# Root mean squares of the input: from bf16 products on the matrix engine to sums on VectorE, and a later start of the key weights

## The chip, the cores and the metric

The kernel runs on the 8 cores of one Trainium2 chip. Each core runs the same program on its own data and exchanges nothing with the others, and the time is that of the slowest core, in device microseconds. A core has a matrix engine (TensorE, PE in the rows; its weight loads are PEld), VectorE (DVE), ScalarE (ACT), GpSimd (POOL) and SyncE (SP). DMAs are issued by ACT, POOL and SP, each with a queue of its own, and all run on the core's 16 DMA engines. SBUF is one array called `arena`; the eight PSUM banks, 512 float32 a partition each, are called `bank`.

## The reference, cut to what matters

The layer reads x (4 sequences of 4096 tokens, 2048 channels) and begins with a root-mean-square norm and one wide projection:

```python
def rms_norm(x, g):
    xf = x.astype(jnp.float32)
    y = xf * lax.rsqrt(jnp.mean(xf * xf, axis=-1, keepdims=True) + EPS)
    return y.astype(x.dtype) * g
...
    h = rms_norm(x, g_attn_norm[l])
    proj = h @ w_in[l]
    q_lat, kv_lat, k_rope, fq, fk, fv, f_logit = jnp.split(proj, split_idx, axis=-1)
```

Then come two attention groups of 8 heads each (one with low-rank latents and rotary keys, one with forget gates), their norms, an output projection, a gated feed-forward block and a last norm. The change lies in the first norm and in the loads of the first stage; the rest of the layer is untouched.

## The kernel before

A core handles one sequence's 4096 keys and half of its queries. x arrives transposed (channels on partitions), cut into 8 tiles of 512 tokens, and each tile into 8 pieces of 256 channels (two chunks k of 128 channels x 512 tokens, float32). The norm is not applied to x: VectorE multiplies each chunk by its gain and rounds it to bf16 (`hb(t)`, L1352), the projections run on that, and each result is multiplied by the token's factor 1/rms when it leaves its PSUM bank. Two forms of this factor are kept: `rb(t)` (128 x 512, the factor along the free axis and equal on all partitions, for results with tokens along the free axis: keys and latents) and `rnat` (128 x 4 a tile, tokens on partitions, for the values).

The factor is made in these steps. ScalarE squares a piece to bf16 (`sq`, two buffers). The matrix engine multiplies the two chunks of squares by a bf16 matrix of ones and adds up all 16 products of a tile in bank 7 ("psq", L898). ScalarE takes Ln and Exp of the bank into `rb(t)` (signals "rbcln", "rbc"). "nat" then makes `rnat`: four float32 products of `rb(t)`'s 128-token blocks with a unit column (L906), copied out of their bank by VectorE.

The order of the work is written by `input_schedule`: a list of steps, which every engine's program walks through, doing its own part of each step and waiting on the others' signals. The kinds that matter here: "vec" (one piece: gains on VectorE, squares on ScalarE, which then asks for the piece three further on, L1162), "psq", "nat", "kl" (48 products of 128x512 that give the key-value latent and the rotary key), "K" (16 products: one FoX head's keys; `key(t, h)`), "kln" (the latent's norm), "V" (48 products of 128x344: one block of 128 tokens of values and gate logits), "ask" (pieces 0 to 2 of the next tile). Tile 0 goes through "vec", "psq" and head 0's keys piece by piece, then heads 1 to 7; tile 1 takes five heads piece by piece. From tile 2 on, the pieces of tile t+1 are woven into the steps of tile t. After tile 7 come a "seam" (forget gates), the last keys, a "chain" of cumulative sums, and the queries.

Seven banks go round among the results; a new result waits until its bank's last one was read. Keys leave through four buffers (`kst`), which SyncE stores to DRAM in the order of the steps; VectorE waits for the store of four keys ago. Before the "kl" step VectorE needs a tile's rotary tables (`cs`), which SyncE loads when it reaches that step.

Loads at the start: ScalarE's queue asks for x, three pieces ahead. GpSimd's queue loads the weights, cast from float32 to bf16 on the way: head 0's key weights `w_fk` at once; heads 1 to 7 and the latent weights `w_kl` behind them when piece 4 of x has landed (L1618); the value weights `w_vf` when piece 14 has. SyncE loads the positions and small constants when piece 3 has landed (L1761), and after that its stores.

## Time and profile before

| | us |
|---|---|
| runs shown | 3691.42 and 4338.34, median 4014.88 |
| profiled execution, time | 3694.34 |
| its span on the slowest core (core 3) | 3692.6 |
| spans of the eight cores | 3677.2 to 3692.6 |
| matrix engine busy | 3589.9 (97%) |
| VectorE busy | 1055.4 (29%) |

The two runs are far apart. The profiled execution lies next to the first, with all cores at a granted clock of 0.994 to 0.996 of TensorE's full one, so it is the execution that the rows of this document tell of. The time is 1.7 us more than the span of its slowest core. In the page's 40 slices (92.3 us each) the matrix engine is at 6 tenths in the first slice and at 9 or more in nearly all the others. Input stage: the first 680 us or so; attention and the rest follow.

### The profile page before, as it was taken

The page shows a single profiled execution, that of the slowest core. Times are in us where ns is not written, and L with a number is a line of the kernel's source. Part 1 is how long each engine was busy: PE and PEld are TensorE (multiplying, and loading weights), DVE is VectorE, ACT ScalarE, POOL GpSimd, SP SyncE. Part 2 cuts the span into 40 slices and gives each one's busy share as a digit, 9 for nine tenths or more (in the row PEclk, how much of TensorE's full clock was granted, in tenths as well). Part 3 has the DMA queues.
Part 4 walks back from the last instruction along what each step waited for, and adds up shares of the span by engine and source line. Part 5 has one row for each costly group of instructions (what it writes and reads, how often), then busy time and mean ns, then how long its engine had stood idle before and what let it go on. Part 6 is the DMA issues. An engine that isn't in the chain of part 4 may idle for free.

```text
span 3692.6 us, 55209 instructions; the slowest of 8 cores (3677.2 to 3692.6 us)
## 1 busy us (share of the span) xinstructions
PE 3589.9 (97%) x21221; PEld 1850.4 (50%) x21221; DVE 1055.4 (29%) x2455; ACT 1037.1 (28%) x1633; POOL 188.2 (5%) x343
## 2 busy tenths in 40 slices
PE   6999999999989999999999999999999999999999
PEld 2555555565655666654444444444444444444444
DVE  3333223466655444435511001000003100100003
ACT  2222221578786665633310000000001000000001
POOL 0000001000010000000000000010010000001000
PEclk8999999999999999999999999999999999999999
DMA  9534435354361511167245555556288555446553
GB/s 197 128 99 110 105 88 120 77 105 86 83 148 47 107 42 48 38 173 245 69 69 77 78 75 77 77 88 94 36 148 229 103 77 77 75 74 110 85 79 103
DMA packets 181902, 364.35 MB, mean 99 GB/s; under 512 B 72112, under 2 KB 110000, under 8 KB 171728
## 3 DMA queue, kind: packets, MB, share of 16 engines
q0 software_dynamic: 46560, 177.66, 30.5%
q1 hardware_dynamic: 125872, 149.62, 14.0%
q10 hardware_dynamic: 9216, 33.56, 3.8%
q8 instruction: 176, 2.88, 0.3%
q14 instruction: 78, 0.64, 0.1%
HBM read 455.90 MB, written 73.47 MB: 143 GB/s over the span
## 4 chain that ended last, share of the span: by engine, by line
PE 93%; DMA 3%; DVE 2%; ACT 1%; issue 1%; DVEq 0%; SPq 0%; ACTq 0%; POOLq 0%
PE bank L88 92%; DVE arena L109 1%; DMA arena<-xT 1%; PE bank L91 1%; ACT arena L94 1%; DVE arena L103 0%; DMA arena<-s_ots 0%; DVE arena L100 0%; DMA arena<-x_own 0%; DMA arena<-w_fk 0%; DVE bank L103 0%; DMA s_ktf<-arena 0%; ACT arena L97 0%; DMA s_ots<-arena 0%; ACT L94 0%
## 5 line engine op out<-in xcount | busy, mean ns | idle before, releaser
L88 PE MATMUL bank<-arena 128*128 128x512 bf16 (+4 forms) x20708 | 3570.5, 334 | 87.9 <-DVE arena L106 18.5
L88 PEld LDWEIGHTS bank<-arena 128*128 128x128 bf16 x20708 | 1822.2, 98 | 1818.4 <-issue 146.2
L94 ACT ACTIVATE arena<-bank 128x1024 bf16<-128x1024 f32 (+1 forms) x496 | 392.0, 791 | 1258.7 <-PE bank L88 1257.3
L94 ACT ACTIVATE arena<-arena 128x512 bf16<-128x512 f32 (+6 forms) x266 | 197.2, 744 | 1053.4 <-DVE arena L103 620.3
L94 ACT ACTIVATE arena<-bank,arena 128x512 bf16<-128x512 f32 (+4 forms) x712 | 385.0, 637 | 291.5 <-PE bank L88 255.0
L103 DVE TENSOR_TENSOR arena<-arena,bank 128x512 bf16<-128x512 f32 x176 | 121.1, 688 | 1076.3 <-PE bank L88 1076.3
L103 DVE TENSOR_TENSOR arena<-bank,arena 128x258 f32<-128x258 f32 (+3 forms) x252 | 143.2, 586 | 693.0 <-PE bank L88 636.1
L109 DVE SCALAR_TENSOR_TENSOR arena<-arena 128x128 bf16<-128x128 f32 (+5 forms) x583 | 248.9, 483 | 63.1 <-ACT arena L94 53.7
L109 DVE SCALAR_TENSOR_TENSOR arena<-bank,arena 128x512 f32<-128x512 f32 (+1 forms) x192 | 137.5, 728 | 141.0 <-PE bank L88 120.8
L100 DVE COPY arena<-bank 128x258 f32<-128x258 f32 (+4 forms) x187 | 81.1, 455 | 203.9 <-PE bank L88 152.7
L103 DVE TENSOR_TENSOR bank<-bank,arena 128x512 f32<-128x512 f32 (+3 forms) x256 | 115.8, 493 | 59.2 <-PE bank L88 58.0
L121 POOL DMA_DIRECT2D arena<-w_gate x88 | 46.5, 529 | 899.1 <-PE bank L88 652.8
L106 DVE TENSOR_SCALAR arena<-bank,arena 128x344 bf16<-128x344 f32 x64 | 25.7, 401 | 182.8 <-PE bank L88 171.2
L100 DVE CAST arena<-bank 128x512 bf16<-128x512 f32 x88 | 59.7, 688 | 63.3 <-PE bank L88 63.2
L106 DVE TENSOR_SCALAR arena<-arena 128x512 bf16<-128x512 f32 (+1 forms) x135 | 60.4, 489 | 45.3 <-DMA arena<-xT 44.5
L121 POOL DMA_DIRECT2D arena<-w_up x88 | 46.6, 530 | 489.3 <-PE bank L88 489.3
L121 POOL DMA_DIRECT2D arena<-w_down x88 | 46.6, 540 | 468.8 <-PE bank L88 452.6
L103 DVE TENSOR_TENSOR arena<-arena 128x4 f32<-128x4 f32 (+9 forms) x151 | 56.9, 382 | 35.2 <-ACT arena L94 21.4
L91 PE MATMUL bank<-arena 128*128 128x128 bf16 (+1 forms) x513 | 41.4, 219 | 6.8 <-DVE arena L109 6.2
L91 PEld LDWEIGHTS bank<-arena 128*128 128x128 bf16 (+1 forms) x513 | 32.6, 98 | 15.4 <-issue 9.3
L106 DVE TENSOR_SCALAR arena<-bank 128x512 bf16<-128x512 f32 x32 | 22.0, 691 | 59.9 <-PE bank L88 59.5
L97 ACT COPY arena<-bank 128x1024 bf16<-128x1024 bf16 x32 | 30.6, 1011 | 12.9 <-PE bank L91 12.9
(32 smaller groups left out, 131.7 us busy)
## 6 DMA issues: line engine op xcount, KB each, us to landing
arena<-w_gate POOLq DMA_DIRECT2D x88, 512.0 KB, 6.1
arena<-w_up POOLq DMA_DIRECT2D x88, 512.0 KB, 6.2
arena<-w_down POOLq DMA_DIRECT2D x88, 512.0 KB, 6.5
arena<-xT ACTq DMA_DIRECT2D x64, 512.0 KB, 5.6
arena<-x_own SPq DMA_DIRECT2D x16, 1024.0 KB, 13.8
out<-arena SPq DMA_DIRECT2D x15, 1024.0 KB, 4.1
s_ktf<-arena SPq DMA_DIRECT2D x64, 128.0 KB, 3.6
s_vf<-arena SPq DMA_DIRECT2D x32, 256.0 KB, 2.1
```

The lines of the kernel that those rows point to most:

```text
L88: return self if self.e is None else self.e.matmul(out, lhsT=lhsT, rhs=rhs, start=start, stop=stop)
L91: return self if self.e is None else self.e.transpose(out=out, in_=in_, identity=identity)
L94: return self if self.e is None else self.e.activation(**kw)
L97: return self if self.e is None else self.e.copy(out=out, in_=in_)
L100: return self if self.e is None else self.e.tensor_copy(out=out, in_=in_)
L103: return self if self.e is None else self.e.tensor_tensor(out=out, in0=in0, in1=in1, op=op)
L106: return self if self.e is None else self.e.tensor_scalar(out=out, in0=in0, scalar1=scalar1, scalar2=scalar2, op0=op0, **kw)
L109: return self if self.e is None else self.e.scalar_tensor_tensor(out=out, in0=in0, scalar=scalar, in1=in1, op0=op0, op1=op1, **kw)
L121: return self if self.e is None else self.e.dma_start(out=out, in_=in_)
```

## The change

Three things change.

First, the squares. For tiles 0 and 1 nothing changes. From tile 2 on, the 16 products of ones a tile are gone. VectorE adds the squares up instead, in bank 7, in float32: behind the gains of each piece (from the second on) it adds the two chunks of the piece before (`add_squares`), and behind the last piece a new step "ssq" adds the last two chunks and writes the sum, still apart for each partition, to `rb(t)`. One float32 product of ones with `rb(t)` (128x512) then adds over the partitions. ScalarE's Ln and Exp follow as before. ScalarE's squares now wait for VectorE's sum of two pieces ago rather than for the product.

Second, `rnat`, for all tiles: "nat" leaves the matrix engine and VectorE. SyncE stores one row of `rb(t)` (512 factors) to a DRAM scratch `s_rn`, waits until it has landed, and reads it back with tokens on partitions, one float32 at a time. The bank that "nat" took is free, so the rotation of banks shifts by one.

Third, the order of loads and steps: the key weights of heads 1 to 7 are asked for when piece 6 of x has landed (before: 4), `w_kl` when piece 11 has (before: at once behind the key weights), positions and constants when piece 7 has (before: 3). In tile 7, head 1's keys move ahead of the first block of values, from behind the seam.

```diff
@@ input_schedule
+        out.append(lambda: put("ssq", t=t))
...
     natural(t)
+    key(t, 1)
     val(t, 0)
...
     put("seam")
-    key(t, 1)
@@ pe_program
-                if kind == "psq":
+                if kind == "psq" and t < 2:
...
-                elif kind == "nat":
...
-                    for blk in range(4):
-                        m = pe.matmul(b[:, blk:blk + 1], rb(t)[:, blk * 128:(blk + 1) * 128], identf[:, 0:1], True, True)
+                elif kind == "psq" and d["c"] == 7:
+                    pe.wait_ge(*l_tri.at("tri"))
+                    pe.wait_ge(*dv_in.at(("ssq", t)))
+                    pe.matmul(banks[7], onesf, rb(t), True, True).then_inc(*pe_in.up(("psq", t, 7)))
@@ act_program
-                        ac.wait_ge(*pe_in.at(("psq", (n - 2) // 8, (n - 2) % 8)))
+                        ac.wait_ge(*(pe_in.at(("psq", (n - 2) // 8, (n - 2) % 8)) if n < 18 else dv_in.at(("sum", n - 2))))
...
-                    ac.wait_ge(*dv_in.at(("rnat", t)))
+                    ac.wait_ge(*l_rn.at(("rnat", t)))
@@ dve_program
+            def add_squares(n):
...
+                if c == 0:
+                    dv.wait_ge(*ac_in.at(("rbcln", t - 1)))
+                    dv.tensor_tensor(banks[7], s[:, 0], s[:, 1], ALU.add).then_inc(*dv_in.up(("sum", n)))
+                else:
...
+                    dv.tensor_tensor(banks[7], banks[7], s[:, 0], ALU.add).then_inc(*dv_in.up())
+                    dv.wait_ge(*dv_in.now())
+                    if c < 7:
+                        dv.tensor_tensor(banks[7], banks[7], s[:, 1], ALU.add).then_inc(*dv_in.up(("sum", n)))
+                    else:
+                        dv.tensor_tensor(rb(t), banks[7], s[:, 1], ALU.add).then_inc(*dv_in.up(("sum", n), ("ssq", t)))
@@ pool_program
-            po.wait_ge(*l_x[4 % 3].at(4))
+            po.wait_ge(*l_x[6 % 3].at(6))
             for h in range(1, 8):
                 po.dma_start(wfk[:, h], w_fk[h]).then_inc(*l_wfk[h].landed("w"))
+            po.wait_ge(*l_x[11 % 3].at(11))
@@ sp_program
-            sp.wait_ge(*l_x[3 % 3].at(3))
+            sp.wait_ge(*l_x[7 % 3].at(7))
...
+                elif kind == "nat":
+                    sp.wait_ge(*ac_in.at(("rbc", t)))
+                    sp.dma_start(RN[t:t + 1, :], rb(t)[0:1, :]).then_inc(*l_rn.landed(("store", t)))
+                    sp.wait_ge(*l_rn.at(("store", t)))
+                    sp.dma_start(rnat[:, t], RN[t].rearrange("(b p) -> p b", p=128), allow_slow_non_contiguous=True).then_inc(*l_rn.landed(("rnat", t)))
```

How the steps move is seen in the engines' orders. The first place is the matrix engine's order over one tile of the middle (tile 2 with the pieces of tile 3; 128x344 are values, 128x1 is "nat"). Before:

```order
L88 MATMUL bank<-arena 128x1 x4
L88 MATMUL bank<-arena 128x512 x104
L88 MATMUL bank<-arena 128x344 x48
L88 MATMUL bank<-arena 128x512 x2
L88 MATMUL bank<-arena 128x344 x96
L88 MATMUL bank<-arena 128x512 x2
L88 MATMUL bank<-arena 128x344 x48
L88 MATMUL bank<-arena 128x512 x86
```

And now, from the values of tiles 0 and 1 on:

```order
L88 MATMUL bank<-arena 128x512 x2
L88 MATMUL bank<-arena 128x344 x336
L88 MATMUL bank<-arena 128x512 x179
L88 MATMUL bank<-arena 128x344 x192
L88 MATMUL bank<-arena 128x512 x81
```

A tile has 179 products of 128x512 (48 of the latent, 128 of the keys, 2 of the latent's norm, 1 of ones in float32) and its 192 of the values stand together; "nat" and the products of squares between them are gone.

The second place is VectorE's order at the end of a tile (the last two blocks of values: 128x344 and 128x8 are their parts; 128x512 TENSOR_SCALAR x2 are a piece's gains; the next tile's latent begins with COPY). Before:

```order
L106 TENSOR_SCALAR arena<-bank,arena 128x344
L106 TENSOR_SCALAR arena<-bank,arena 128x8
L106 TENSOR_SCALAR arena<-arena 128x512 x2
L100 COPY arena<-bank 128x512 x2
L103 TENSOR_TENSOR arena<-bank,arena 64x512 x2
```

And now:

```order
L106 TENSOR_SCALAR arena<-arena 128x512 x2
L103 TENSOR_TENSOR bank<-bank,arena 128x512 x2
L106 TENSOR_SCALAR arena<-bank,arena 128x344
L106 TENSOR_SCALAR arena<-bank,arena 128x8
L103 TENSOR_TENSOR bank<-bank,arena 128x512
L103 TENSOR_TENSOR arena<-bank,arena 128x512
L100 COPY arena<-bank 128x512 x2
```

The last piece's gains now stand ahead of the tile's last block of values, with two additions behind them, and the two additions of "ssq" stand between that block and the latent.

The third place is SyncE's order at the start, behind the constants (s_ktf are stores of keys, s_rope stores of the rotary tables). Before:

```order
L121 DMA arena<-c_ones 128x128
L121 DMA s_ktf<-arena 128x512 [waits dv_in] x5
L121 DMA s_rope<-arena 32x1024 [waits ac_in]
L121 DMA s_rope<-arena 32x1024 x3
L121 DMA s_rope<-arena 32x1024 [waits dv_in]
```

And now:

```order
L121 DMA arena<-c_ones 128x128
L121 DMA s_ktf<-arena 128x512 [waits dv_in] x2
L121 DMA s_rn<-arena 1x512 [waits ac_in]
L121 DMA arena<-s_rn 128x4x1 [waits l_rn]
L121 DMA s_ktf<-arena 128x512 [waits dv_in] x3
L121 DMA s_rope<-arena 32x1024 [waits ac_in]
```

Tile 0's store of factors and the wait for its landing now stand between the second and the third store of keys.

## Rows read from the trace of the kernel before

**Rows 1.** the page's engine row: busy us, share, instructions.

```profile
PE 3589.9 (97%) x21221; PEld 1850.4 (50%) x21221; DVE 1055.4 (29%) x2455; ACT 1037.1 (28%) x1633; POOL 188.2 (5%) x343
```

**Rows 2.** waits of the matrix engine, whole run: us, times, longest.

```profile
PE bank L88 <- DVE arena L106: 18.5, 5, 7.1
PE bank L88 <- ACT arena L94: 18.0, 33, 3.6
PE bank L88 <- DMA arena<-w_fk: 15.1, 1, 15.1
```

**Rows 3.** the same view, 114 to 700 us, all its rows.

```profile
PE bank L88 <- ACT arena L94: 5.4, 2, 3.6
PE bank L88 <- DVE arena L103: 1.0, 1, 1.0
```

**Rows 4.** stretches: us, busy us (count) by engine, PEclk, DMA share, GB/s.

```profile
0.00:15.00 15.00, 0.00 (x0) 0.00 (x0) 2.05 (x8) 3.40 (x3) 0.88 (x5) 1.00 0.81 176
15.00:39.00 24.00, 10.65 (x28) 3.32 (x28) 4.79 (x11) 5.63 (x6) 5.84 (x11) 0.74 0.94 195
39.00:67.00 28.00, 27.75 (x123) 12.77 (x124) 16.13 (x23) 6.57 (x7) 0.00 (x0) 0.92 1.00 176
67.00:81.00 14.00, 8.72 (x39) 3.55 (x37) 4.20 (x9) 4.00 (x4) 0.00 (x0) 1.00 1.02 288
81.00:110.00 29.00, 28.98 (x131) 13.14 (x130) 6.03 (x13) 7.07 (x8) 2.16 (x4) 0.94 0.91 163
110.00:114.00 4.00, 0.39 (x4) 0.33 (x4) 1.89 (x3) 0.83 (x2) 0.00 (x0) 0.74 1.02 182
114.00:134.00 20.00, 19.98 (x82) 8.50 (x83) 9.39 (x15) 2.90 (x5) 0.00 (x0) 0.88 0.37 101
```

**Rows 5.** the same view: one tile of the middle; keys alone.

```profile
200.00:270.00 70.00, 70.00 (x392) 38.39 (x391) 22.56 (x44) 16.00 (x22) 0.00 (x0) 1.00 0.37 97
602.00:612.00 10.00, 10.00 (x48) 4.50 (x47) 5.59 (x22) 0.44 (x1) 0.00 (x0) 1.00 0.94 131
```

**Rows 6.** matrix engine by shape, 0-700 us: count | busy, mean ns

```profile
L88 PE MATMUL bank<-arena 128*128 128x1 f32 x64 | 7.6, 240 | 0.0
...
L88 PE MATMUL bank<-arena 128*128 128x256 f32 x4 | 1.0, 379 | 0.0
```

**Rows 7.** timeline of the matrix engine around one "nat".

```profile
45.06 2.05 PE L88 MATMUL bank<-arena 128*128 128x512 bf16 x13
```

**Rows 8.** VectorE by shape, whole run: adding into a PSUM bank.

```profile
L103 DVE TENSOR_TENSOR bank<-bank,arena 128x512 f32<-128x512 f32 x64 | 42.8, 695 | 45.5 <-PE bank L88 44.5
```

**Rows 9.** the chain that ended last, start: start us, us, what.

```profile
21.63 16.89 DMA arena<-xT
...
60.88 7.60 DMA arena<-xT
...
69.76 10.28 DMA arena<-xT
...
99.45 12.17 DMA s_ktf<-arena
```

**Rows 10.** DMA issues, 0 to 130 us: count, KB each, median us to landing.

```profile
arena<-xT ACTq DMA_DIRECT2D x16, 512.0 KB, 8.7
arena<-w_vf POOLq DMA_DIRECT2D x4, 1032.0 KB, 21.4
...
s_ktf<-arena SPq DMA_DIRECT2D x16, 128.0 KB, 11.9
...
arena<-c_ones SPq DMA_DIRECT2D x1, 64.0 KB, 30.1
```

**Rows 11.** loads of x, 0 to 130 us: time to landing.

```profile
DMA to landing us min/median/max: 4.0/8.7/16.9
```

**Rows 12.** the same view of w_vf: issues, and time to landing.

```profile
L121 POOL DMA_DIRECT2D arena<-w_vf x4: 538/553/576, 85.9 to 87.5; - x4
...
DMA to landing us min/median/max: 11.2/21.4/30.2
```

**Rows 13.** timeline, VectorE after the rotary tables: start, us, count [idle].

```profile
119.42 1.41 DVE L103 TENSOR_TENSOR arena<-bank,arena 64x512 f32<-64x512 f32 x2 [5.75 <-DMA arena<-s_rope]
...
128.44 1.28 DVE L103 TENSOR_TENSOR arena<-bank,arena 128x512 bf16<-128x512 f32 x2
```

**Rows 14.** timeline, the seam after tile 7's last values.

```profile
590.36 0.98 ACT L94 ACTIVATE arena<-bank,arena 128x344 bf16<-128x344 f32 x2 [6.02 <-PE bank L88]
...
591.10 0.54 POOL L121 DMA_DIRECT2D arena<-w_ql  x1 [503.09 <-PE bank L88]
...
592.70 1.02 ACT L94 ACTIVATE arena<-arena 128x256 f32<-128x256 f32 x2 [1.36 <-DVE arena L106]
```

**Rows 15.** DMA issues, 134 to 590 us.

```profile
s_ktf<-arena SPq DMA_DIRECT2D x41, 128.0 KB, 3.3
...
s_cq<-s_rope SPq DMA_DIRECT2D x8, 128.0 KB, 6.3
```

**Rows 16.** the same view, 590 to 620 us.

```profile
arena<-w_ql POOLq DMA_DIRECT2D x1, 2048.0 KB, 18.4
```

More of the change, by code:

```diff
@@ L118, in memset, with dma_start @@
         return self if self.e is None else self.e.memset(ap, v)
-    def dma_start(self, out, in_):
-        return self if self.e is None else self.e.dma_start(out=out, in_=in_)
+    def dma_start(self, out, in_, **kw):
+        return self if self.e is None else self.e.dma_start(out=out, in_=in_, **kw)
 def blk_n(m, ty):
@@ L147, in natural @@
     def natural(t):
-        put("nat", t=t, uses=take(1))
+        put("nat", t=t)
     def prep(t, before=None):
@@ L665, in build_program @@
     ROPE_f = ROPE.rearrange("r f t -> (r f) t")
+    RN = scratch("s_rn", [8, 512], F32)
     CQ = scratch("s_cq", [4, 128, 2, 512], F32)
@@ L799, in build_program @@
         l_id, l_gat, l_cst, l_invf, l_pos = sig("l_id"), sig("l_gat"), sig("l_cst"), sig("l_invf"), sig("l_pos")
-        l_rope, l_x, l_cs = sig("l_rope"), sigs("l_x", 3), sig("l_cs")
+        l_rope, l_x, l_cs, l_rn = sig("l_rope"), sigs("l_x", 3), sig("l_cs"), sig("l_rn")
         l_wkl, l_wvf, l_wfk, l_wql, l_wqr = sigs("l_wkl", 4), sigs("l_wvf", 4), sigs("l_wfk", 8), sig("l_wql"), sigs("l_wqr", 2)
@@ L905, in pe_program @@
                     m.then_inc(*pe_in.up(("psq", t, c)))
-                elif kind == "nat":
-                    n = d["uses"][0]
-                    pe.wait_ge(*l_id.at("id"))
-                    pe.wait_ge(*ac_in.at(("rbc", t)))
-                    b = bank_for(n)
-                    for blk in range(4):
-                        m = pe.matmul(b[:, blk:blk + 1], rb(t)[:, blk * 128:(blk + 1) * 128], identf[:, 0:1], True, True)
-                    m.then_inc(*pe_in.up(("acc", n), ("nat", t)))
+                elif kind == "psq" and d["c"] == 7:
+                    pe.wait_ge(*l_tri.at("tri"))
+                    pe.wait_ge(*dv_in.at(("ssq", t)))
+                    pe.matmul(banks[7], onesf, rb(t), True, True).then_inc(*pe_in.up(("psq", t, 7)))
                 elif kind in ("kl", "ql"):
@@ L1181, in act_program @@
                 elif kind == "psq" and d["c"] == 7:
-                    if t % 2 == 1 and t > 1:
-                        ac.wait_ge(*dv_in.at(("bank", LAST_USE[t - 2])))
-                        ac.wait_ge(*pe_in.at(("nat", t - 2)))
                     ac.wait_ge(*dv_in.at("epsb"))
@@ L1337, in rope_step @@
                     dv.tensor_scalar(t1, sinT, -1.0).then_inc(*dv_in.up(("rope", 2)))
+            def add_squares(n):
+                t, c = n // 8, n % 8
+                s = sq[:, n % 2]
+                dv.wait_ge(*ac_in.at(("sq", t, c)))
+                if c == 0:
+                    dv.wait_ge(*ac_in.at(("rbcln", t - 1)))
+                    dv.tensor_tensor(banks[7], s[:, 0], s[:, 1], ALU.add).then_inc(*dv_in.up(("sum", n)))
+                else:
+                    if c == 7 and t % 2 == 1 and t > 2:
+                        dv.wait_ge(*l_rn.at(("store", t - 2)))
+                    dv.wait_ge(*dv_in.now())
+                    dv.tensor_tensor(banks[7], banks[7], s[:, 0], ALU.add).then_inc(*dv_in.up())
+                    dv.wait_ge(*dv_in.now())
+                    if c < 7:
+                        dv.tensor_tensor(banks[7], banks[7], s[:, 1], ALU.add).then_inc(*dv_in.up(("sum", n)))
+                    else:
+                        dv.tensor_tensor(rb(t), banks[7], s[:, 1], ALU.add).then_inc(*dv_in.up(("sum", n), ("ssq", t)))
             for d in IN:
@@ L1353, in dve_program @@
                         dv.tensor_scalar(hb(t)[:, k], xs[:, n % 3, kk], gat[:, k:k + 1]).then_inc(*dv_in.up(("h", t, k)))
-                elif kind == "nat":
-                    n = d["uses"][0]
-                    dv.wait_ge(*pe_in.at(("acc", n)))
-                    dv.tensor_copy(rnat[:, t], banks[n % 7][:, 0:4]).then_inc(*dv_in.up(("bank", n), ("rnat", t)))
+                    if t > 1 and c > 0:
+                        add_squares(n - 1)
+                elif kind == "ssq":
+                    add_squares(t * 8 + 7)
                 elif kind == "kl":
@@ L1410, in dve_program @@
                         dv.wait_ge(*s_v[v].at(d["v"] - 2))
-                    dv.wait_ge(*dv_in.at(("rnat", t)))
+                    dv.wait_ge(*l_rn.at(("rnat", t)))
                     dv.wait_ge(*pe_in.at(("acc", n[1])))
```

## The prediction

> **What bounds the kernel now.** I read the page's engine row first: the matrix engine is busy 97% of the span, VectorE 29% [rows 1]. Its waits come next, and where in time they stand. Over the whole run the largest are 18.5 us on VectorE's gains (that is, on x), 15.1 us once on the first key weights, and 18.0 us in 33 pieces on ScalarE [rows 2]; from 114 to 700 us only 6.4 us are left, 3.6 of them at 114 us itself [rows 3]. So the input stage has two parts with different limits. In the table of stretches the matrix engine is busy 96.5 of the first 134 us, part of it at a lowered clock (PEclk 0.74 from 15 to 39 us), while the DMA share is 0.91 to 1.02 from 15 to 114 us [rows 4]: the start is bound by its loads. From there on a tile has 70.0 busy us in 70 [rows 5]: what is taken off the matrix engine there comes off the time, as long as nothing else takes its place.
>
> **Squares, tiles 2 to 7.** Where keys alone run, 48 products, the two at the edges cut, fill 10 us: 0.215 us each [rows 5]. Removed are 6 x 16 = 96, so 20.6 us. Added are six float32 products of 128x512. The nearest row is the float32 form of 256 columns: its four passes (two products of two) are busy 1.0 us, and a pass lasts 0.379 us [rows 6], so each next one starts (1.0 - 0.38) / 3 = 0.21 us later: as much for 256 float32 columns as for 512 bf16 ones. With 512 columns a product costs 4 x 0.215 = 0.86 us, six 5.2 us. Net: -15.5 us. The Trainium skill's "TensorE: Matmul & The Clock Gate" (Back-to-back issue gap) gives some 131 ns as the sustained spacing of products of 512 columns and calls 216 ns the isolated one; by that the net is (96 - 24) x 0.131 = 9.4 us and the whole time 6 us longer. The row has 0.215 in a steady stream, and I go by the row.
>
> **"nat".** Around one of them 13 records take 2.05 us [rows 7]; five are bf16 products at 0.215, and the last record's tail is 0.16, so its eight passes take 0.81 us (the 64 of the eight "nat" are busy 7.6 us [rows 6], 0.95 each: the upper bound). Six in the bound part: -4.9 us. Those of tiles 0 and 1 belong to the start.
>
> **VectorE's additions.** A 128x512 addition into a bank takes 0.695 us [rows 8]; 96 are 66.7 us, 11.1 a tile. VectorE is busy 22.6 us in a tile's 70 [rows 5] and would be at some 34 of 66.6. Cost: 0, hidden beside the products. If that cover went, all 66.7 us would be the upper bound (a rival below). The sum is ready in time: behind a tile's last values VectorE has that block's parts and two additions, 1.4 us, and the matrix engine has 48 products, 10.3 us, before it wants "ssq". Then it is 0.4 us later with the factor (0.86 against two products), in front of VectorE's rotary step, which waits for the tables.
>
> **The way through DRAM.** SyncE now waits for its own store; queued behind are the stores of keys, and behind those VectorE, when a fourth buffer is wanted. In tiles 2 to 7 stores of keys land in 3.3 us at the median, the slowest strided copies in 6.3 [rows 15]. One wait of 2 to 6 us stands against four buffers of 16 x 0.215 = 3.4 us each. The factors are wanted after eight heads of keys, 27.5 us on (in tile 7 after two heads and a block of values, 14 us), and two trips are 4 to 13 us. Cost: 0; if late, values wait in their banks, of which seven go round.
>
> **Head 1's keys in tile 7.** Now one head, 3.4 us, stands between the last values and the "chain". ScalarE has its input ready at 592.70 + 1.02, which is 3.4 us after it began to empty the last values [rows 14], itself 0.1 to 0.2 us after their last product. Price: +0.3 us. The query weights are asked for behind the last values and take 18.4 us [rows 14, 16], 19.3 in all; six heads and the chain are 21.5 us, before 24.9. Hidden, by 2.2 us.
>
> **The start.** I count it to the first block of values, which needs the value weights: 82 products behind the gap at 110 to 114 us bring it to 134 us [rows 4]. Today pieces 5 to 7 of x share the DMA engines with the weights: the last is under way 16.9 us [rows 9], where the quickest piece takes 4.0 [rows 11]. The change lets them through alone, so tile 0's squares end some 12 us earlier. Its keys then run as their weights land, and tile 1's pieces are asked for some 8 us earlier than at 60.9 us [rows 9]. But no byte goes away. The engines are nearly full from 15 us until the value weights have landed, at 87.5 + 30.2 = 117.7 us [rows 4, 12]; asking later leaves them emptier for some 3 us behind x, and latent weights right ahead of the value weights fill the 0.91 at 81 to 110 us, 2.6 us. So the value weights land at about 118 us as before. They release what comes next: under them stores of keys take 12.2 us [rows 9], 11.9 at the median of the start [rows 10], the rotary tables queue behind these and land 1.6 us after the weights (VectorE takes them up at 119.4), and VectorE has emptied the bank that the first values want at 128.44 + 0.7 = 129.1 us [rows 13]. The matrix engine, now at 134, would be there by 126, from a gap that comes 8 us earlier; so the bank's 129.4 decides: -4.6 us. Bounds: DMA engines full from 15 to 118 us would bring it 4 us further down (-8.7); value weights 10 us late give +5.5.
>
> **Sum.** -15.5 - 4.9 + 0.3 - 4.6 = -24.7 us against the profiled execution's own 3694.34 us: **3669.6 us**. That execution is 2.9 us above the first run shown and 8% under the median of the two, which I leave aside, as the second run is 17% above the first.
>
> **The rivals.** (1) The start pays off: weights come as the keys use them, and the first values begin 10 to 15 us earlier. For it: tile 0's x is 12 us earlier. Against it: the full DMA engines. Total -20.1 - 12 = 3662 us. Chance 0.12.
>
> (2) The start loses: the latent weights, asked for at piece 11, travel with pieces 12 to 15. Pieces that share took 10 to 17 us instead of 4 [rows 9, 11]; the last would then land after 95 us and the latent's products, the stores of keys and the first values follow, 4 to 6 us later than now. The Trainium skill's "DMA: Bandwidth & Descriptors" (Queues, rings and completion order) says that an engine goes round-robin between its queues by packets; by that a late load of weights takes turns with x all the same, as this rival has it. Total -20.1 + 5 = 3679 us. Chance 0.16.
>
> (3) Slower than before: VectorE, which works in order, becomes what the banks wait for. Place: the woven steps of tiles 2 to 6, where two additions stand behind each piece's gains and ahead of the next bank to be emptied. It decides once VectorE's work and its waits fill a tile's 66.6 us; then each addition lengthens the tile. Price: +66.7, total 3669.6 + 66.7 = 3736 us. Against it: 34 of 66.6, and seven banks. Chance 0.03.
>
> (4) It doesn't get what it takes off: rotary tables or x become what a tile waits for, and tiles stay at 70 us. Against it: DMA share 0.37 in a tile [rows 5]. Total about 3694 - 5 = 3689 us. Chance 0.03.
>
> **How the numbers follow.** The forecast (start between -8.7 and +3) has 0.66 and reaches from 3665 to 3677 us. Rivals 1 and 2 widen this to 3662 and 3679. Cores of one execution differ by 15 us, and the slowest counts, so I add some 10 us on both sides: 3651 to 3689 us. Two per cent, about what a measurement of this kernel can tell from no change, is 74 us: none of the cases reaches that. Faster by over 2% 0.02, within 2% 0.96, slower by over 2% 0.02, for what I have not thought of.
>
> **What would show it.** Tiles of 66.6 us in the middle without a wait of the matrix engine; float32 products at 0.86 us; VectorE's additions at 0.7 us and at about half its time busy; first values at 129 us and value weights landing near 118 us. It is wrong if waits on VectorE appear between 134 and 590 us, if a float32 product takes more than twice 0.86 us, or if the first values begin before 122 or after 138 us.

## The result and the profile after

The changed kernel takes 0.9951 of the time of the kernel before, with a 95% interval from 0.9941 to 0.9960. That is 18 us of some 3691 us, with 15 to 22 us inside the interval. Its profiled execution took 3669.99 us (span 3668.4 us); the one before took 3694.34 us. The forecast was 3669.6 us with a range from 3651 to 3689 us, so the profiled execution stands within half a microsecond of it. That closeness flatters it: the median of the other executions counted is some 3675 us, the saving of 24.7 us that was forecast lies outside the interval, and one term of the sum was wrong. (Some executions of both kernels lie far above these, with one or both dies at a lower clock; they are left out of every ratio and every mean here.)

The page's engine row for the changed kernel (columns as in [rows 1]):

```profile
PE 3544.5 (97%) x20698; PEld 1835.0 (50%) x21073; DVE 1116.5 (30%) x2537; ACT 1034.1 (28%) x1633; POOL 188.3 (5%) x343
```

VectorE is busy 61 us more than in [rows 1] and the matrix engine 45.4 us less. The latter overstates what was saved, since the row holds 375 fewer products than weight loads where [rows 1] has equally many: those records are missing. So I read the stages instead. The stretch from 200 to 270 us, which answers to [rows 5]:

```profile
200.00:270.00 70.00, 69.79 (x381) 37.97 (x384) 32.88 (x59) 16.28 (x23) 0.00 (x0) 1.00 0.33 99
```

The matrix engine of this core has no wait here, nor anywhere from 134 to 590 us; I put the 0.21 us that lack from 70 down to the missing records. VectorE went from 22.56 to 32.88 us busy in 70 and nothing waits for it. On two other cores, 0 and 2, the matrix engine has one wait on VectorE, of 1.75 and 1.89 us, just before 140 us. VectorE was then late with a bank because it had stood before its rotary tables (core 0):

```profile
137.86 1.41 DVE L103 TENSOR_TENSOR arena<-bank,arena 64x512 f32<-64x512 f32 x2 [7.31 <-DMA arena<-s_rope]
```

So the tiles of the middle are shorter and still bound by the matrix engine.

The stretches of the start, which answer to [rows 4] with the same columns:

```profile
0.00:15.00 15.00, 0.78 (x2) 0.36 (x3) 2.73 (x10) 3.40 (x3) 0.88 (x5) 1.00 0.82 185
15.00:39.00 24.00, 15.61 (x48) 5.15 (x48) 5.49 (x13) 7.66 (x8) 3.72 (x7) 0.79 0.72 161
39.00:67.00 28.00, 22.04 (x98) 9.72 (x99) 17.82 (x26) 6.37 (x6) 0.00 (x0) 0.96 0.94 214
67.00:81.00 14.00, 13.73 (x61) 6.15 (x62) 2.94 (x7) 4.50 (x5) 2.17 (x4) 0.96 0.96 212
81.00:110.00 29.00, 21.95 (x89) 9.13 (x89) 4.25 (x8) 4.71 (x5) 2.17 (x4) 0.82 1.01 173
110.00:114.00 4.00, 1.61 (x7) 0.58 (x6) 0.26 (x1) 0.00 (x0) 0.00 (x0) 1.00 1.03 190
114.00:134.00 20.00, 17.96 (x75) 7.85 (x77) 10.94 (x17) 3.84 (x6) 0.00 (x0) 0.91 0.43 112
```

The matrix engine does 5 us more between 15 and 39 us than before, because tile 0 is there earlier, and 7 us less between 81 and 110 us. The DMA share from 15 to 39 us fell from 0.94 to 0.72: the engines that bound the start now stand partly idle there, and are full from 81 to 110 us (1.01, before 0.91).

To compare the kernels I cut each core's span at its first and its last product of 344 columns, that is at the first and last values. Means over the eight cores, in us:

| | first values | first to last values | the rest |
|---|---|---|---|
| before | 130.7 (128.0 to 134.1) | 456.2 | 3099.5 |
| changed | 130.7 (126.4 to 135.4) | 439.2 on six cores, 441.2 on two | 3095.0 |

The middle became 17.0 us shorter on six cores, and 2 us less on the two with the wait. The first values begin as late as before, although tile 0's last piece of x lands at 26.1 instead of 37.8 us. The rest is 4.5 us shorter, of which 3.4 are the head of keys that moved forward into the middle. The start is therefore what the experiments were about.

### The profile page after: what moved, and what is told of

Its sections match the earlier page's. It is cut to its first block, busy times and chain, and to the rows that moved or that the text cites. A ratio compares the mean times of both kernels' runs of the same rounds, so it can differ in the third digit from the quotient of the medians.

```text
span 3668.4 us, 54732 instructions; the slowest of 8 cores (3656.5 to 3668.4 us)
## 1 busy us (share of the span) xinstructions
PE 3544.5 (97%) x20698; PEld 1835.0 (50%) x21073; DVE 1116.5 (30%) x2537; ACT 1034.1 (28%) x1633; POOL 188.3 (5%) x343
## 4 chain that ended last, share of the span: by engine, by line
PE 92%; DMA 3%; DVE 2%; issue 1%; ACT 1%; DVEq 0%; SPq 0%; ACTq 0%; POOLq 0%
PE bank L88 92%; DMA arena<-xT 1%; DVE arena L109 1%; PE bank L91 1%; ACT arena L94 1%; DMA s_ktf<-arena 1%; DVE arena L103 0%; DVE arena L100 0%; DMA arena<-s_ots 0%; DMA s_rn<-arena 0%; DVE bank L103 0%; DMA arena<-w_fk 0%; ACT arena L97 0%; DVE arena L106 0%; DVEq L82 0%
## 5 line engine op out<-in xcount | busy, mean ns | idle before, releaser
L88 PE MATMUL bank<-arena 128*128 128x512 bf16 (+5 forms) x20185 | 3523.8, 333 | 108.8 <-ACT arena L94 20.7
L109 DVE SCALAR_TENSOR_TENSOR arena<-arena 128x128 bf16<-128x128 f32 (+5 forms) x583 | 249.2, 484 | 62.9 <-ACT arena L94 49.1
L103 DVE TENSOR_TENSOR bank<-bank,arena 128x512 f32<-128x512 f32 (+3 forms) x334 | 170.4, 542 | 67.8 <-PE bank L88 58.5
L100 DVE COPY arena<-bank 128x512 bf16<-128x512 bf16 (+2 forms) x179 | 79.9, 468 | 194.0 <-PE bank L88 142.0
L106 DVE TENSOR_SCALAR arena<-bank,arena 128x344 bf16<-128x344 f32 x64 | 25.7, 401 | 138.3 <-PE bank L88 127.2
L91 PEld LDWEIGHTS bank<-arena 128*128 128x128 bf16 (+1 forms) x513 | 32.6, 98 | 15.6 <-issue 9.6
## 6 DMA issues: line engine op xcount, KB each, us to landing
s_ktf<-arena SPq DMA_DIRECT2D x64, 128.0 KB, 2.4
```

Source lines behind the costliest of these rows:

```text
L88: return self if self.e is None else self.e.matmul(out, lhsT=lhsT, rhs=rhs, start=start, stop=stop)
L91: return self if self.e is None else self.e.transpose(out=out, in_=in_, identity=identity)
L100: return self if self.e is None else self.e.tensor_copy(out=out, in_=in_)
L103: return self if self.e is None else self.e.tensor_tensor(out=out, in0=in0, in1=in1, op=op)
L106: return self if self.e is None else self.e.tensor_scalar(out=out, in0=in0, scalar1=scalar1, scalar2=scalar2, op0=op0, **kw)
L109: return self if self.e is None else self.e.scalar_tensor_tensor(out=out, in0=in0, scalar=scalar, in1=in1, op0=op0, op1=op1, **kw)
```

## The experiments

All ratios are against the kernel before on the same chip. Cores of one execution differ by 1 to 4 us (standard deviation) in when their first values begin, so that a mean over eight is good to about 1 us. Each is from one execution, and the runs are from four chips, on which the mean core of the kernel before takes 3683 to 3686 us: a difference of 1 or 2 us in first values between two runs is not settled by them.

**Old start.** The sums as changed, the loads as before.

```
-            po.wait_ge(*l_x[6 % 3].at(6))
+            po.wait_ge(*l_x[4 % 3].at(4))
             ... first key weights
-            po.wait_ge(*l_x[11 % 3].at(11))
             ... latent weights
-            sp.wait_ge(*l_x[7 % 3].at(7))
+            sp.wait_ge(*l_x[3 % 3].at(3))
             ... positions, frequencies
```

> The changed kernel with the loads of the start asked for as before (key weights behind piece 4 of x, latent weights right behind them, constants behind piece 3); squares, the way through DRAM and head 1's keys as changed. Theory A (the gain is the matrix engine's products alone, 20.1 us, and the new order of loads is worth nothing by the first values): first values on the mean of the cores at 130 us, within 2 us of the changed kernel's 130.7; from the first to the last block of values 439.2 us as changed; time 3670 to 3677 us, within 3 us of the changed kernel. Theory B (the new order costs what rival 2 said, 4 to 6 us, and hides a larger gain elsewhere): first values 4 to 6 us earlier than in the changed kernel, time 3666 to 3670 us. Theory C (the new order is worth the 4.6 us of the forecast): first values near 134 us, time 3676 to 3681 us.

Measured: 0.9932 (0.9905 to 0.9960), executions from 3664.9 to 3668.4 us. First values at 127.0 us, middle 439.2 us. This is nearest to theory B: with the loads as before, the first values begin 3.7 us earlier than in either kernel. How much of that the change of "nat" brings is read below, against "sums only".

**Start only.** The kernel before with the same three waits as changed, nothing else.

> The kernel before with the new order of loads alone (key weights behind piece 6, latent weights behind piece 11, constants behind piece 7); squares and factors as before. Theory A: first values on the mean of the cores at 130 to 132 us, as before (130.7), from the first to the last block of values 456.2 us as before, time 3689 to 3695 us. Theory B: first values at 134 to 137 us, time 3695 to 3698 us. Theory C: first values at 126 us, time 3686 to 3688 us.

Measured: 0.9995 (0.9967 to 1.0024), first values at 129.1 us (130.7 in the kernel before). That is no difference in the time. Tile 0's x landed at 25.4 instead of 37.8 us here as well, and it bought nothing; nor does the new order cost the kernel before anything, so theories B and C both fall.

**Sums only.** The kernel before with VectorE's sums and the ones product; "nat", the order of head 1's keys and the loads as before.

```
+                elif kind == "psq":
+                    if d["c"] == 7:
                         ...
+                        pe.matmul(banks[7], onesf, rb(t), True, True).then_inc(*pe_in.up(("psq", t, 7)))
```

> The kernel before with the squares of tiles 2 to 7 added up by VectorE and one float32 product a tile, alone; the token-order factors by four products as before, loads as before, head 1's keys in tile 7 as before. Theory A: 96 products of 0.215 us less, six of 0.86 us more: from the first to the last block of values 456.2 - 15.5 = 440.7 us, time 15 to 16 us below the kernel before, 3675 to 3678 us. Rival (VectorE's additions lengthen the tiles, or a float32 product costs twice): the stretch at 446 us or more, with waits of the matrix engine on VectorE between 140 and 590 us, time 3682 us or more.

Measured: 0.9942 (0.9904 to 0.9980); middle 440.6 us on every core, which is 15.6 us less than before, as theory A has it. First values at 129.0 us. Up to there this kernel does the same work as the kernel before (its sums begin with tile 2), so 1.7 of the 3.7 us in "old start" lie between executions or chips. The other 2.0 us (129.0 to 127.0, on the same chip) are what "nat" gives at the start when it leaves the matrix engine.

**Additions twice.** Behind each sum but a tile's last two, VectorE multiplies the bank by 1.0 once more; the values stay the same.

```
+            def again():
+                dv.wait_ge(*dv_in.now())
+                dv.tensor_scalar(banks[7], banks[7], 1.0).then_inc(*dv_in.up())
```

> The changed kernel with a multiplication of bank 7 by 1.0 behind each of VectorE's additions but the last two of a tile: 14 more operations a tile on 128x512 float32 in PSUM, near 0.7 us each, some 10 us of VectorE a tile and 59 in all. Theory A (the additions are hidden with room to spare): VectorE at about 43 us in a tile of 66, no waits of the matrix engine on VectorE between 140 and 590 us, first to last block of values 439 to 440 us, time within 2 us of the changed kernel. Rival (VectorE is near the point from which it decides): the stretch grows by 10 us or more, up to 59 us, time 3685 to 3733 us.

Measured: 0.9959 (0.9918 to 0.9999), middle 439.2 us as without them. The stretch from 200 to 270 us of this kernel:

```profile
200.00:270.00 70.00, 70.00 (x387) 37.79 (x385) 44.26 (x76) 18.15 (x25) 0.00 (x0) 1.00 0.31 99
```

VectorE is busy 44.26 us now and the matrix engine still has all 70. The additions were hidden with room to spare; the rival in which the banks wait for VectorE falls.

**Constants early.** The changed kernel with SyncE's wait back at piece 3, so that positions and frequencies land at 21 to 23 us instead of 39 to 42.

> The changed kernel with positions and constants asked for behind piece 3 of x, as before, the weights as changed. First values on the mean of the cores were at 130.7 us in the changed kernel and at 127.0 with all loads as before. Theory S (SyncE's part of the start costs the difference: constants under the flood of key weights, the row of factors and its wait behind them, the stores of keys behind that): constants land before 30 us, the first store of keys by 45 us, tile 1's pieces are asked for near 52 us, first values at 126 to 128 us. Theory W (the latent weights beside pieces 12 to 15 cost it): the last piece of tile 1 still lands near 88 us, first values at 129.5 to 131.5 us.

Measured in one execution: first values at 128.2 us, 2.5 us before the changed kernel's. With cores this far apart (123.2 to 133.7) that is 1.5 to 2 standard errors: it points to the constants, and does not settle it.

**Latent weights at once.** The changed kernel without the wait for piece 11.

> The changed kernel with the latent weights right behind the key weights, not behind piece 11. Theory W (latent weights beside pieces 12 to 15 cost the 3.7 us): latent weights land near 69 us, pieces 12 to 15 in 4 to 6 us each, the last near 85 us, first values at 126 to 128 us. Theory S (SyncE's part): first values at 129.5 us or later, since constants and the row of factors still stand behind the key weights and now the latent weights too.

Measured in one execution: first values at 132.0 us. The simple remedy does not help, and theory W falls: piece 15 of x now takes 4.9 us on the mean core (13.8 in the changed kernel), yet it lands at 87.7 us (88.6) and the first values are no earlier. Waits of its matrix engine up to 134 us (us, times, longest):

```profile
PE bank L88 <- DVE arena L106: 16.3, 3, 13.9
```

One wait of 13.9 us for tile 1's x replaces several shorter ones: the latent weights land at 67.3 instead of 90.5 us, and tile 1's first pieces wait behind them.

**Row later.** In tile 0 SyncE's way through DRAM is done behind the last store of keys.

> The changed kernel with tile 0's row of factors stored and read back behind the last of tile 0's stores of keys, not between the second and the third; all loads as changed. Theory S2 (SyncE's wait for its own store, with the stores of keys and of the rotary tables behind it, costs the difference): third store of keys some 10 us earlier, rotary tables stored earlier, first values at 127 to 128.5 us. Otherwise (the wait stands behind the constants anyway and costs nothing more, theory W or the constants alone): 129.5 to 131.5 us.

Measured in one execution: first values at 129.8 us, within the uncertainty of the changed kernel's 130.7. The third store of keys was issued at 44.5 instead of 53.9 us, and what stands behind it came forward by no more than 1.1 us (the first store of tile 1's keys is issued at 96.1 instead of 97.2). In tile 0 SyncE's wait lasts 15.0 us, but what it holds up is not what the start waits for.

**Values behind the store.** With the old order of loads, three of the four pieces of the value weights are asked for only when tile 1's first store of keys (head 0's) has landed.

```
             for i in range(4):
+                if i == 1:
+                    j = STORE_OF["K", 0, 1]
+                    po.wait_ge(*s_k[j % 4].at(STORES[j]))
                 po.dma_start(wvf[:, i * 4:(i + 1) * 4], ...)
```

(Where an expectation calls this the second half, it is the last three quarters; what another calls the store of head 1's keys of tile 0 is this same store, head 0's of tile 1.)

> The changed kernel with the loads of the start as before (first values at 127.0 us), and the value weights in two parts: the first quarter behind piece 14 of x as before, the other three when tile 1's first store of keys has landed. This is for the 12 us which that store takes under the value weights, while the matrix engine waits for VectorE and VectorE for the store. Theory (that store decides when the latent's norm can go on): the store lands in 2 to 4 us, the gap of 4 us of the matrix engine near 108 us goes or falls below 1.5 us, value weights land at 118 to 122 us, some 8 us later than now, still in time; first values at 118 to 122 us, time 5 to 9 us below that with the old loads, 3657 to 3662 us. Rival (the value weights decide): first values at 127 us or later, a wait on them, time 3665 us or more.

Measured: 3665.6 and 3666.1 us, as with the old start alone; first values at 125.5 us, middle 441.5 us. The theory's 3657 to 3662 us are missed. Stores of keys landing, from 80 to 125 us, here and in the changed kernel in that order:

```profile
DMA to landing us min/median/max: 1.9/2.6/11.9
```
```profile
DMA to landing us min/median/max: 2.0/14.2/16.6
```

A store takes 2.6 us at the median here, where the first four go ahead of most of the value weights, and the matrix engine's gap near 105 us is gone. A new one came further on. Waits of VectorE from 90 to 135 us, and of the matrix engine from 81 to 135 us, in this kernel:

```profile
DVE arena L103 <- DMA arena<-s_rope: 24.7, 2, 19.0
```
```profile
PE bank L88 <- DVE arena L103: 5.5, 2, 4.7
```

Now VectorE stands 19.0 us before its rotary tables, which queue under the value weights, and the matrix engine waits 4.7 us for the bank that VectorE has not emptied.

**Tables early.** The same, and tile 0's rotary tables loaded right behind tile 0's last store of keys.

```
+                    if t == 0 and h == 7:
+                        sp.wait_ge(*l_rope.at("rope"))
+                        tables(0)
```

> The changed kernel with the old order of loads, the second half of the value weights asked for behind the store of head 1's keys of tile 0 (as in the run before), and, new here, tile 0's rotary tables loaded right behind tile 0's last store of keys instead of under the value weights. Theory T (the 19 us for which VectorE waited for its tables in the run before were what held the first banks): that wait of VectorE goes, the first block of values begins at 121 to 123 us on the mean core (127.0 with the old order alone, 125.5 in the run before), 1 to 2 us of it come back as waits for the value weights inside the first block, so the stretch from first to last values is 440 to 441 us, and the time is 3659 to 3663 us. Theory V (the value weights, which then landed at 118.8 us, decide): the first values begin at 125 us or later or wait inside their first block for as long as they begin earlier, and the time is 3664 to 3668 us, no better than with the old order alone.

Measured: 0.9914 (0.9885 to 0.9943), executions from 3658.8 to 3661.6 us, the best of all. First values at 120.4 us, middle 439.2 to 440.8 us. Its stretches at the end of the start:

```profile
81.00:110.00 29.00, 29.00 (x136) 13.10 (x135) 13.57 (x22) 7.30 (x9) 2.16 (x4) 1.00 0.73 139
110.00:134.00 24.00, 23.76 (x139) 13.34 (x138) 7.15 (x12) 3.49 (x6) 0.00 (x0) 1.00 0.71 180
```

The matrix engine is busy all of 81 to 110 us at the full clock (1.00), where the changed kernel had 21.95 of 29 at 0.82.

**Tables alone.** The old order of loads with the early tables, and the value weights asked for as before.

> The changed kernel with the old order of loads and tile 0's rotary tables loaded right behind tile 0's last store of keys, and nothing else: the value weights are all asked for behind piece 14 again. It is the fourth corner of a square: neither (first values at 127.0 us on the mean core, 3665 us), the value weights held back alone (125.5 us, 3666 us), both (120.4 us, 3661 us). Theory (two waits in series on the same path, the store of keys under the value weights at about 104 us and the tables behind it; either left standing holds the first values): the matrix engine's gap of 4 us at 103 to 108 us stays, VectorE's wait of 6 us for its tables goes without being missed, the first values begin at 126 to 127.5 us and the time is 3663 to 3667 us. Rival (the tables alone are what the first values wait for, holding the value weights back adds nothing): first values at 120 to 122 us, 3658 to 3662 us.

Measured: 3666.1 and 3668.5 us, first values at 127.2 us. Waits of VectorE from 95 to 135 us, and of the matrix engine, in this kernel:

```profile
DVE arena L103 <- DMA s_ktf<-arena: 10.8, 2, 9.9
```
```profile
PE bank L88 <- ACT arena L94: 3.9, 2, 3.7
```

No wait for the tables is left, and nothing is won: VectorE still waits 9.9 us for a store of keys and the matrix engine 3.7 us behind it. With the two runs before and the old start this is a full square of first values: 127.0 with neither, 127.2 with the tables, 125.5 with the value weights held back, 120.4 with both. The spans of the mean core, each against the kernel before on its own chip, say the same: 21.3, 21.0, 22.7 and 31.3 us less. Two waits stand in series, and only taking both away pays.

**Key weights alone.** The changed kernel with the constants at piece 3 and the latent weights at once, so that it differs from the old start in one number: the first key weights wait for piece 6, not 4.

> The changed kernel, where only the first key weights wait for piece 6 of x; the latent weights are asked for right behind them again, and the constants (positions, frequencies) behind piece 3 again. Theory (late constants together with the latent weights travelling beside pieces 14 and 15 are the whole loss of the new start): the latent weights land near 65 us (90.5 in the changed kernel), piece 15 of x near 83 us (88.6), and the first values begin at 126 to 127 us on the mean core, as with the old order (127.0). Rival (they are not: letting pieces 5 to 7 through alone itself leaves the transfers behind): the first values begin at 129 us or later (130.7 in the changed kernel, 128.2 with only the constants early).

Measured in one execution: 3671.7 us, first values at 131.0 us. The theory falls: I had put the whole loss on the constants and on the latent weights beside pieces 14 and 15, and with this one number alone the first values are 4.0 us behind the old start's. The matrix engine's timeline (start, us, what, [idle before]):

```profile
49.67 10.31 PE L88 MATMUL bank<-arena 128*128 128x512 bf16 x47
71.73 4.57 PE L88 MATMUL bank<-arena 128*128 128x512 bf16 x13 [11.76 <-DVE arena L106]
```

It finishes tile 0's keys early, then stands 11.76 us before tile 1's x. The wait for x has moved from tile 0 to tile 1.

**All three.** Key weights alone, the value weights held back and the tables early.

> The run before this one (only the key weights wait for piece 6) with the second half of the value weights behind the store of head 1's keys of tile 0 and tile 0's rotary tables loaded behind tile 0's last store of keys. If theory T of the first of these runs holds and the new order of the key weights costs nothing by itself: first values at 120 to 122 us on the mean core, time 3658 to 3662 us. If the value weights decide: 125 us or later, 3664 us or more. If the order of the key weights costs by itself: 2 us or more behind the first of these runs.

Measured: 0.9929 (0.9907 to 0.9952), first values at 124.8 us. That is 4.4 us behind "tables early" with the old order, on the same chip: about the same price of the key weights' wait as in the run before.

**All executions.** First values are of one execution a run. The spans of all cores are known for every execution, and they say something else of the new order. In us, means over the executions counted, less the same for the kernel before on the same chip; the last column is the standard deviation of the eight cores:

| run | executions | mean core | slowest core | cores differ by |
|---|---|---|---|---|
| start only | 7 | -0.6 | +0.3 | 3.4 |
| sums only | 5 | -15.5 | -14.5 | 2.6 |
| old start | 5 | -21.3 | -22.0 | 1.9 |
| additions twice (new order of loads) | 6 | -21.2 | -17.8 | 4.9 |
| tables early | 3 | -31.3 | -31.4 | 3.5 |
| all three | 3 | -25.2 | -25.9 | 2.3 |

The first four rows are from one chip. "Additions twice" has the start of the changed kernel, and its mean core is as fast as with the old start; only its slowest core is 4 us behind, because the cores lie further apart. The changed kernel's own 26 executions have this spread too (5.0 us). So what the new order of loads costs in the time is there the spread of the cores; later first values alone do not account for it. Why the cores spread is open.

## Why the prediction came out, and where it was wrong

**The middle was right.** Its terms were -15.5 us for the squares and -4.9 us for "nat"; with the 3.44 us of a head of keys that moves into it, -16.96 us. Measured: 456.2 to 439.2, -17.0 us, on six cores. The squares alone gave -15.6 us. With 0.215 us for each of the 96 products that went, the six float32 ones cost 20.6 - 15.6 = 5.0 us, 0.83 each (0.86 forecast); the runs show the difference of the two and not each by itself. Matrix engine by shape, 0 to 700 us, answering to [rows 6]:

```profile
L88 PE MATMUL bank<-arena 128*128 128x512 f32 x12 | 6.1, 592 | 0.0
```

The 12 records belong to six products: 1.0 us busy each, the tail of the last pass included. The Trainium skill's "TensorE: Matmul & The Clock Gate" (Back-to-back issue gap) gives 131 ns as the sustained spacing, by which, as an estimate, the squares would have brought 9.4 us. The run with the sums alone measured 15.6, so here the measurement decides for 0.215.

**VectorE was right.** Its additions, 134 to 590 us:

```profile
L103 DVE TENSOR_TENSOR bank<-bank,arena 128x512 f32<-128x512 f32 x78 | 54.6, 700 | 8.1
```

0.700 us each, against 0.695 in [rows 8]; 32.88 us busy in 70 (for which I had 34 in 66.6); and doubling them costs nothing. One sign of being wrong that the prediction named did appear, waits on VectorE between 134 and 590 us, once on each of two cores (1.75 and 1.89 us); VectorE was late there by its rotary tables and not by the additions.

**The way through DRAM was right.** In tiles 2 to 7 no engine's wait for it reaches the matrix engine. In tile 7 SyncE issues its load 1.5 us after its store. In tile 0 it is 15 us, for which "row later" shows no effect beyond 1 us.

**Head 1's keys** were put at +0.3 us. The input of ScalarE is ready 3.35 us after it began to empty the last values (578.10 less 574.75, for which I had 3.4):

```profile
574.75 0.98 ACT L94 ACTIVATE arena<-bank,arena 128x344 bf16<-128x344 f32 x2 [6.02 <-PE bank L88]
577.08 1.02 ACT L94 ACTIVATE arena<-arena 128x256 f32<-128x256 f32 x2 [1.35 <-DVE arena L106]
```

A price as small as that cannot be told here from 0.

**The start was wrong: -4.6 us forecast, 0 measured.** The sentence that failed is "the matrix engine, now at 134, would be there by 126, from a gap that comes 8 us earlier; so the bank's 129.4 decides". The gap did not come earlier. Means over the cores, in us:

| | before | changed | old start |
|---|---|---|---|
| tile 0's last x landed | 37.8 | 26.1 | 36.9 |
| tile 1's first x asked for | 60.2 | 54.6 | 58.5 |
| latent weights landed | 62.9 | 90.5 | 61.2 |
| tile 1's last x landed | 85.4 | 88.6 | 83.3 |
| first store of tile 1's keys issued | 95.5 | 97.2 | 92.7 |
| that store landed | 108.2 | 108.7 | 104.7 |
| value weights landed | 113.9 | 116.3 | 110.9 |
| first values | 130.7 | 130.7 | 127.0 |

Down to the second row the forecast's order holds, with 5.6 us of its 8. Then the lead is lost between piece 11 and piece 15 of x. The profile of the changed kernel shows three places:

```profile
15.00:20.00 5.00, 4.71 (x17) 1.66 (x15) 1.96 (x5) 2.57 (x3) 0.00 (x0) 1.00 0.45 155
25.00:30.00 5.00, 3.15 (x8) 0.77 (x8) 1.94 (x4) 2.80 (x3) 3.72 (x7) 0.73 0.40 71
55.00:60.00 5.00, 4.60 (x22) 1.86 (x20) 3.28 (x5) 2.09 (x2) 0.00 (x0) 1.00 0.56 128
81.00:90.00 9.00, 2.00 (x10) 0.66 (x9) 0.88 (x2) 1.01 (x1) 0.62 (x2) 0.74 1.02 187
```

In places from 15 to 30 us, and again from 55 to 60, the DMA engines of this core are half idle. Over the cores I work out, as one less the share times the length, 5.5 us of idle time from 15 to 30 us (before 2.3) and 1.6 us from 55 to 60 us (before 0.1): 4.7 us more than before, where I had allowed 3. Up to the landing of the value weights it is 9.5 against 7.2 us, and they land 2.4 us later on the mean core: the loads are behind by about what the engines stood idle. From 81 to 90 us the matrix engine then does 2.00 us of work in 9 on this core, 4.5 on the mean core (8.99 before): piece 15 travels beside the latent weights then. The chain of waits of this core (start us, us, what), answering to [rows 9]:

```profile
56.28 7.77 DMA s_ktf<-arena
...
75.07 13.78 DMA arena<-xT
...
101.57 12.01 DMA s_ktf<-arena
```

Piece 15 took 13.78 us, and the store of keys under the value weights 12.01 us, as before. I had let the latent weights fill the 0.91 at 81 to 110 us, which gives 2.6 us back. They do fill it, the share there being 1.01, but the last pieces of x travel beside them. In the kernel before, the latent weights landed at 62.9 us, behind the first key weights, while the matrix engine had tile 0's keys to do. The value weights, which I had at about 118 us, are at 91.0 + 28.2 = 119.2 us on this core, answering to [rows 12]:

```profile
L121 POOL DMA_DIRECT2D arena<-w_vf x4: 548/563/573, 89.4 to 91.0; - x4
...
DMA to landing us min/median/max: 10.9/20.0/28.2
```

Of rival 2 (x sharing with the latent weights, all that follows later) the first step is seen, in piece 15. That this is what holds the first values is not: with the latent weights at once piece 15 takes 4.9 us and the first values begin at 132.0, no earlier.

Against the old loads the new ones lose first values (130.7 with the new loads and 130.3 in "additions twice", against 127.0 with the old). This loss was met by a gain that I left out. Of "nat" I wrote that "Those of tiles 0 and 1 belong to the start", and then counted them nowhere. With the old loads they and the bank that they took are 2.0 us of first values (129.0 to 127.0). A loss and a gain, neither of them in the sum at its size, came near to cancelling, and that was luck. The loss goes with the change of "nat": in the kernel before, the same order of loads costs no first values (129.1 in "start only", 129.0 in "sums only"). Why, no run shows.

Forecast was -20.1 - 4.6 = -24.7 us. The means over the eight cores show -16.5 in the middle (the two cores with the wait taken in), 0 at the start and -4.5 in the rest, together -21 (for the rest the forecast's terms make -3.44 + 0.3 = -3.1; the difference is within what cores differ by). The two slowest cores differ by 24.2 us only because the one of the kernel before stands 6 us above its mean and the other 3; the ratio says -15 to -22, and over its 26 executions the changed kernel's slowest core stands 7.6 us above the mean.

The parts of the loss are not all separated. That the key weights' wait for piece 6 costs some 4 us of first values, with "nat" changed, was seen twice: 127.0 to 131.0 between chips and in one execution, and 120.4 to 124.8 on one chip, where the mean core of three executions each is 6.1 us slower. With that wait in place, holding the latent weights back moves the first values from 131.0 to 128.2, and late constants take them to 130.7; each of these two is from one execution with an uncertainty of over 1 us, and which of them matters stays open.

**What the start waits for** is shown: a store of keys and the rotary tables, both under the value weights. The prediction named both, with 12.2 us for the store and the tables "queue behind these". It took them for what follows the value weights and not for something that could be moved. With both moved, and the old order of loads, the first values begin 6.6 us earlier and the time is 3660 us, better than both kernels. On the slowest core of that run the next of the kind stands in the chain of waits: tile 1's row of factors, 2 KB, stored under the same value weights.

```profile
104.42 14.51 DMA s_rn<-arena
```

The Trainium skill's "DMA: Bandwidth & Descriptors" (Queues, rings and completion order) says that an engine takes turns between its queues by packets. The runs here show that queues share, a store of 128 KB taking 12 us beside the value weights and 2.6 us without them; in what turns they do it no run shows.

## What to carry to other kernels

Where one engine is full and another has slack, a removed instruction is worth its spacing in a steady row of its kind, and here that was forecast to a few tenths of a microsecond. Where transfers bound a stretch, letting one of them through first may only choose what is late, as it did here: ask what the engines do while it goes alone, and what the held transfer will meet later. If taking away one wait brings nothing, look which wait stands right behind it and take both away before the idea is given up.

## What was unexpected of the hardware

A store of 2 KB (the row of factors) took 14.5 us beside the value weights in "tables early". A store of 128 KB of keys, issued 0.4 us ahead of it on the same queue, took 14.8. Away from these weights, in the changed kernel's tile 7, SyncE's load was issued 1.5 us after the store. Being small did not help it past the large ones. And a gap of the matrix engine costs more than its length. Behind a wait of 7.00 us for x, in the changed kernel, it works at the lower of its two clocks (1.2 GHz, granted 0.50) until about 95.5 us, and is at the full one (1.00) from 96 us on:

```profile
89.59 22.08 PE L88 MATMUL bank<-arena 128*128 128x512 bf16 x86 [7.00 <-DVE arena L106]
90.00:95.00 5.00, 5.00 (x13) 1.73 (x13) 0.88 (x2) 1.11 (x2) 1.55 (x3) 0.50 1.02 167
96.00:99.00 3.00, 3.00 (x16) 1.35 (x15) 0.00 (x0) 1.07 (x1) 0.00 (x0) 1.00 1.01 165
```

Its products follow each other every 0.43 us there, against 0.215 at the full clock: for the 14 products from 89.6 to 95.5 us some 3 us on top of the 7.
